# Eight FFN2 weight blocks loaded behind the first gate's blocks, and the gates' bias rows stacked in one product

## The chip, the cores and the metric

The kernel runs on the eight cores of one Trainium2 chip. Each core computes 128 of the 1024 tokens of the output; it reads the same weights as the others and its own stretch of the inputs, and the cores exchange nothing. The time is that of the slowest core in device microseconds, lower is better. The clock of TensorE (PE below) has two levels, 1.2 and 2.4 GHz, and the profile gives the granted clock of a stretch as a share of 2.4 GHz.

## The reference

One layer of a hybrid block: a first SwiGLU feed-forward (FFN1), then three branches from the same normalised rows h (an mLSTM, a sliding-window attention, a cross-attention into 256 memory tokens), each projected and scaled by a sigmoid gate, an output projection, and a second SwiGLU (FFN2). Cut to the lines that matter here:

```python
x = x + 0.5 * swiglu(rms_norm(x, ffn1_norm), ffn1_w_in, ffn1_w_out)
h = rms_norm(x, mix_norm)
(m_q, m_k, m_v, m_i, m_f, m_o, s_q, s_k, s_v, c_q, gate_pre) = split(h @ w_in)
y_a = sigmoid(m_o) * rms_norm(mlstm(m_q, m_k, m_v, ...))      # 4 heads
y_b = swa_sinks(s_q, s_k, s_v, sinks)                          # 8 heads, window 128
y_c = mem_attention(c_q, c_k, c_v)                             # 4 heads
g_a, g_b, g_c = split(sigmoid(gate_pre + b_gate))              # 3 x 1024 channels
merged = g_a * (y_a @ w_br_ml) + g_b * (y_b @ w_br_sw) + g_c * (y_c @ w_br_mx)
x = x + merged @ w_out
x = x + 0.5 * swiglu(rms_norm(x, ffn2_norm), ffn2_w_in, ffn2_w_out)
```

## The kernel before

Every core first computes FFN1 and h for all tokens up to its own 128 (padded to 1024), since the mLSTM needs the state that the earlier tokens leave; from there on it works on its own 128 tokens only. The weights come as one stream of blocks of 128 x 1024 values (512 KB). All of these loads are issued by one queue, SyncE's (SP), in the order of the table `LOAD_ORDER`; each waits for the semaphore that says that its place in memory is free, and the ones behind it wait with it. The wait and the issue are in `load`, line 833. Blocks before FFN2's go round four buffers, `raw0` to `raw3`. FFN2's 66 blocks go round 21 buffers: the same four and `raw4` to `raw20`. `raw4` to `raw11` lie where `h_hi` and `h_lo`, the rows of h, were; `raw12` and up lie in memory of the branches.

Where precision asks for it, a product is made of three passes over fp32r operands (`passes`, lines 925 to 927): a weight block in `raw` is rounded to a high part by ScalarE (`split_hi`, line 638) and the rest is made by GpSimd or VectorE (`split_lo`, line 648). The parts lie in four places, named `unit_his`, `third_hi` and `fourth_hi` in the trace (two of the four are parts of `unit_his`), and `_los`/`_lo` for the rests. A place is free when PE is done with the block that had it. The last of every four gate blocks is not split and is multiplied as plain fp32 (line 1308).

The stages that matter, in the order of PE's program, with the names of the blocks:

- own projections (`own_group`, line 1198, and line 1234 for SV): blocks CQ, SK, SQ, SV, MQ, MO, multiplied straight from `raw`;
- the state (`turned_state(0..3)`, lines 925 to 927 with `kw_hi`): the turned rows of h times the weighted keys. Each of the four calls reads two of the eight row groups of h and ends with one count of `state_full`;
- V: four blocks V0 to V3, split, used by lines 925 to 927 and 1281 to 1283; their last matmul brings the semaphore `block_done` to `B_V + 4`;
- gates: six groups (`gate_group(g)`) of four blocks, called G0 to G23 here; each group begins with the bias (line 1299), then three split blocks and a plain one. Between the groups stand pieces of the attentions and of the mLSTM;
- branches (line 1418, blocks BR), output projection (line 1443, blocks OUT), and FFN2 (blocks F0 to F65).

In the gate stage each split block's load waits until the block four earlier in the ring has been split, and its splitting waits until PE is done with the split block four earlier. Thirteen FFN2 blocks, F0 to F12, are loaded ahead of the rest: table `EARLY` says behind which gate block each goes. F0 to F7 wait until all of V is done:

```python
elif n >= B_FFN2:
    sp.wait_ge(block_done, B_V + 4)
    sp.wait_ge(h_own_ready, 1)
```

The bias of a gate group is added by two products of six rows: `sel_r` (six rows, each with ones in its own group's 128 columns) picks row g of `bg_hi` and of `bg_lo`, the two parts of the 6 x 512 biases. ScalarE issues the small DMAs of `sel` and `bg` in its own queue (lines 1718 and 1719) and rounds `sel_r` and `bg_hi` (1762, 1763), VectorE makes `bg_lo` (2251).

Of the kernel before, what the change touches and what calls it, by code (L numbers as in the profile page):

```python
# [20 lines left out]
F32R = mybir.dt.float32r  # L21
I32 = mybir.dt.int32
ALU = mybir.AluOpType
ACT = mybir.ActivationFunctionType
# [3 lines left out]
P = 128  # L28
# [3 lines left out]
HT = T // 2  # L32
# [14 lines left out]
MXH = 4  # L47
NGATE = 6
EPS = 1e-6
SCRATCH = 1024  # L50
LINE = 1024
GRAIN = 32
# [14 lines left out]
B_V = B_MO + 4  # L67
B_GATE = B_V + 4
B_BR = B_GATE + 4 * NGATE
B_OUT = B_BR + 12  # L70
B_FFN2 = B_OUT + 8
# [188 lines left out]


LOAD_ORDER = [*range(B_OUT + 8)]
EARLY = (1, 3, 5, 7, 9, 11, 13, 15, 17, 19, 20, 22, 38)
for _j, _after in enumerate(EARLY):
    LOAD_ORDER.insert(LOAD_ORDER.index(B_GATE + _after) + 1, B_FFN2 + _j)
LOAD_ORDER += range(B_FFN2 + len(EARLY), NB)
assert sorted(LOAD_ORDER) == [*range(NB)]

# [9 lines left out]
def build(nc, xT, xrows, memT, pos, ceil_d, neg_d, wts, cols_d, const_d, sel_d, bg_d, out):  # L278
    with ExitStack() as top:
# [90 lines left out]
        eh.close()  # L370

        eo, sb = era("left")
        sel_r = sb("sel_r", [NGATE, NGATE * P], F32R)[:, :]
        bg_hi, bg_lo = (sb(n, [NGATE, HT], F32R)[:, :] for n in ("bg_hi", "bg_lo"))
        raw += [sb(f"raw{RAWS + i}", [P, 1024]) for i in range(RAWS_OWN)]


# [50 lines left out]
        r1.close()  # L428

        r2, sb = era("right")  # L430
        sel = sb("sel", [NGATE, 8 * P])
        bg = sb("bg", [NGATE, HT])
        negrow = sb("negrow", [1, 2 * P])
        q_mx = sb("q_mx", [P, 4, P])
        q_sw = sb("q_sw", [P, 4, P])
# [368 lines left out]
        @block.sync  # L804
        def _(sp):
            def load_first(m):

                if m >= RAWS:
                    sp.wait_ge(*first_split(m - RAWS))
                sp.dma_start(raw[m % RAWS][:, :], wts[m]).then_inc(raw_loaded[m % RAWS], 16)  # L810

            def load(n):

                if n >= B_FFN2 + RAWS + RAWS2:
                    m = n - RAWS - RAWS2
                    sp.wait_ge(*(split_signal(m) if is_split(m) else (block_done, m + 1)))
                elif n >= B_FFN2 + RAWS2:
                    sp.wait_ge(block_done, B_FFN2)
                elif n >= B_FFN2 + RAWS_OWN:

                    for signal in (((block_done, B_V + 4),), ((block_done, B_V + 4),), (mx_scores,), (mx_out,),
                                   (y_a_done,))[min(n - B_FFN2 - RAWS_OWN, 4)]:
                        sp.wait_ge(*signal)
                elif n >= B_FFN2:

                    sp.wait_ge(block_done, B_V + 4)
                    sp.wait_ge(h_own_ready, 1)
                elif n >= RAWS:
                    m = n - RAWS
                    sp.wait_ge(*(split_signal(m) if is_split(m) else (block_done, m + 1)))  # L830
                else:
                    sp.wait_ge(*first_split(FIRST + n - RAWS))
                sp.dma_start(raw_of(n)[:, :], wts[FIRST + n]).then_inc(raw_loaded[raw_slot(n)], 16)

            def load_rows(j):
                sp.dma_start(x_rows[:, j, :], xrows[j]).then_inc(x_in[j], 16)

            sp.dma_start(cols[:, :], cols_d).then_inc(cols_in, 16)
            for r in range(4):
                load_rows(ROWS[r])  # L840
            for tile in range(2):
                load_first(tile_block(tile, A_ROWS))
            for r in range(4, NT):
                load_rows(ROWS[r])
            for tile in range(2):
                load_first(tile_block(tile, B_ROWS))
            sp.wait_ge(hs_filled, len(FILLS))
            for k in range(KD):
                sp.dma_start(x1[:, k, :], xT[:, k, :]).then_inc(x_in[k], 16)
            for m in range(RAWS, FIRST):  # L850
                load_first(m)
            sp.wait_ge(unit_done, UNIT["in", NF - 1, P5] + 1)
            sp.dma_start(cst[:, :], const_d).then_inc(const_in, 16)
            for n in range(RAWS):
                load(n)

            sp.wait_ge(u_ready, len(U_READY))
            sp.dma_start(memx[:, :, :], memT).then_inc(cols_in, 16)
            for n in LOAD_ORDER[RAWS:]:
                load(n)  # L860
            for i in range(2):
                sp.wait_ge(y_ready, i + 1)
                sp.dma_start(out[:, half(i)], y_out[:, half(i)]).then_inc(out_done, 16)
            sp.wait_ge(out_done, 32)
# [57 lines left out]
        def _(pe):  # L922
# [205 lines left out]
            n = B_K + 2  # L1128
# [161 lines left out]
            def gate_group(g):  # L1290
                dst = bank[g % 2]
                if g >= 2:
                    pe.wait_ge(gate_done, g - 1)
                else:
                    pe.wait_ge((state_split, cst_ready)[g], 1)
                if g == 0:
                    pe.wait_ge(own_scaled, 2)
                for part in (bg_hi, bg_lo):
                    pe.matmul(dst, sel_r[:, g * P:(g + 1) * P], part, start=part is bg_hi, stop=False)
                for b in range(4):  # L1300
                    n = B_GATE + 4 * g + b
                    pe.wait_ge(*(split_signal(n) if is_split(n) else loaded(n)))
                    for c in range(2):
                        k = 2 * b + c
                        if is_split(n):
                            mm = passes(dst, o_hi[:, k, :], o_lo[:, k, :], *row_weight(n, c), False, False)
                        else:
                            mm = pe.matmul(dst, own[:, k, :], raw_of(n)[:, half(c)], start=False, stop=c == 1)  # L1308
                    mm.then_inc(block_done, 1)
# [186 lines left out]
        def _(act):  # L1496
# [263 lines left out]
            round_state(2)  # L1760
            round_state(3)
            act.activation(sel_r, sel[:, 0:NGATE * P], ACT.Copy).then_inc(own_hi, 1)
            act.activation(bg_hi, bg[:, :], ACT.Copy).then_inc(own_hi, 1)
            act_splits(act, *G(0, 0, 4))

            def gate(g):
# [86 lines left out]
        def _(dve):  # L1853
# [394 lines left out]
            split_state(2)  # L2248
            split_state(3)
            dve.wait_ge(own_hi, 3)  # L2250
            dve.tensor_tensor(bg_lo, bg[:, :], bg_hi, ALU.subtract).then_inc(own_scaled, 1)
            dve_splits(dve, *G(0, 0, 2))

            dve.wait_ge(block_done, B_V + 4)
# [135 lines left out]
                dve.scalar_tensor_tensor(y_out[:, half(t)], bank[6 + t], 0.5, x_tok[:, half(t)], ALU.mult, ALU.add).then_inc(y_ready, 1)  # L2390


def constants():

    c = np.zeros((P, NCONST), np.float32)
    i = np.arange(P)
    c[:, C_ONE:C_ONE + P] = 1.0
    c[:, C_BLK:C_BLK + P] = (i[:, None] // 64 == i[None, :] // 64)
    for o in (0, 64):
        for d in range(8):  # L2400
            c[o + d + 8, C_PERM + o + d] = -1.0
            c[o + d, C_PERM + o + d + 8] = 1.0
    c[:, C_MASK:C_MASK + P] = (i[:, None] <= i[None, :])
    c[:, C_BLK2:C_BLK2 + 2] = (i[:, None] // 64 == np.arange(2)[None, :])

    s = np.zeros((NGATE, 8 * P), np.float32)
    for r in range(NGATE):
        s[r, r * P:(r + 1) * P] = 1.0
    for h in range(MLH):
        s[h, 6 * P + h * 64:6 * P + (h + 1) * 64] = 1.0  # L2410
    return c, s


def weight_stream(w):
# [122 lines left out]
```

## Time and profile before

| | before |
|---|---|
| median of 3 runs | 1035.38 us (1034.43 to 1110.65) |
| the profiled execution, its own time | 1034.18 us |
| its span on the slowest core, core 1 | 1032.4 us |
| spans of the eight cores | 1023.9 to 1032.4 us |
| PE, busy share of the span | 97% |
| VectorE / ScalarE / GpSimd (DVE / ACT / POOL) | 72% / 43% / 57% |
| DMA: moved | 119.84 MB, 116 GB/s over the span |

The busy shares are averages over stages with different limits. The profiled execution's own time is 1.8 us above its span (what lies around the first and the last instruction) and 1.2 us under the median.

### The profile page before, as it was taken

Reading aid. Unit: us, or ns where it says so; the run is one execution under the profiler, and the core shown is the slowest. Engines: PE = TensorE matmul, PEld = TensorE weight load, DVE = VectorE, ACT = ScalarE, POOL = GpSimd, SP = SyncE. Lnnn points to the kernel's source line nnn. Section 1 sums busy time; section 2 is a strip of 40 time slices with the busy share of each in tenths; the row PEclk is TensorE's granted clock in tenths of the full one; section 3 lists DMA queues with packets and bytes.
Section 4 is the critical chain, followed back from the end, with each engine's and each line's share of the span. In section 5 each row is a group of like instructions: output and inputs, shape, how many; then the busy total and the mean of one; then the engine's idle time right before and its main releaser. Section 6 shows DMA issues by size and latency. Waiting matters only on the chain.

```text
span 1032.4 us, 12690 instructions; the slowest of 8 cores (1023.9 to 1032.4 us)
## 1 busy us (share of the span) xinstructions
PE 997.8 (97%) x4666; PEld 806.2 (78%) x4666; DVE 747.2 (72%) x782; ACT 444.0 (43%) x690; POOL 590.3 (57%) x402
## 2 busy tenths in 40 slices
PE   4899999999999999999999999999999979999998
PEld 3678788888888888888888888778899847636887
DVE  4987768585959778685859588889949343456997
ACT  6543132424333342424333343554645156426775
POOL 2677387887877877878878878678404022000000
PEclk8999999999999999999999999999999888999999
DMA  7332021121111121121211111312364086689992
GB/s 248 121 124 82 0 77 47 41 82 41 63 62 41 49 74 42 48 75 41 83 41 62 62 42 52 143 41 66 99 211 162 28 297 250 239 292 332 338 326 120
DMA packets 33072, 119.84 MB, mean 116 GB/s; under 512 B 3681, under 2 KB 3938, under 8 KB 32882
## 3 DMA queue, kind: packets, MB, share of 16 engines
q1 hardware_dynamic: 32832, 118.87, 34.7%
q8 instruction: 38, 0.62, 0.2%
q10 hardware_dynamic: 178, 0.15, 0.1%
q14 instruction: 24, 0.20, 0.1%
HBM read 118.48 MB, written 0.52 MB: 115 GB/s over the span
## 4 chain that ended last, share of the span: by engine, by line
PE 87%; DVE 5%; DMA 3%; issue 2%; POOL 1%; ACT 1%; SPq 0%; ACTq 0%; DVEq 0%; POOLq 0%
PE pair L972 12%; PE pair L973 12%; PE pair L974 12%; PE pair L925 7%; PE pair L927 7%; PE pair L926 7%; PE pair L1055 6%; PE pair L1056 6%; PE pair L1054 6%; DMA raw<-in_weights 3%; PE pair L1198 3%; PE pair L1418 2%; PE pair L1443 1%; PE pair L1308 1%; PE pair L1152 1%
## 5 line engine op out<-in xcount | busy, mean ns | idle before, releaser
L972 PE MATMUL pair<-hs_hi,unit_his 128*128 128x512 f32 x616 | 243.5, 395 | 8.7 <-DVE hs_lo L1942 3.7
L973 PE MATMUL pair<-hs_lo,unit_his 128*128 128x512 f32 x616 | 242.0, 393 | 0.0
L974 PE MATMUL pair<-hs_hi,unit_los 128*128 128x512 f32 x616 | 242.0, 393 | 0.0
L1885 DVE SCALAR_TENSOR_TENSOR x<-pair,x 128x1024 f32<-128x1024 f32 x126 | 154.3, 1224 | 15.5
L749 POOL TENSOR_TENSOR unit_los<-raw,unit_his 128x512 fp32r<-128x512 f32 x101 | 140.5, 1393 | 33.8 <-ACT unit_his L745 33.0
L972 PEld LDWEIGHTS pair<-hs_hi,unit_his 128*128 128x128 f32 x616 | 116.9, 190 | 36.9 <-DVE hs_lo L1942 5.7
L974 PEld LDWEIGHTS pair<-hs_hi,unit_los 128*128 128x128 f32 x616 | 117.0, 190 | 24.6
L973 PEld LDWEIGHTS pair<-hs_lo,unit_his 128*128 128x128 f32 x616 | 117.0, 190 | 23.9
L745 ACT ACTIVATE unit_his<-raw 128x512 fp32r<-128x512 f32 x101 | 63.5, 631 | 93.8 <-PE pair L974 75.3
L749 POOL TENSOR_TENSOR unit_los<-keep,unit_his 128x512 fp32r<-128x512 f32 x60 | 91.2, 1520 | 21.6 <-ACT unit_his L745 21.6
L745 ACT ACTIVATE unit_his<-keep 128x512 fp32r<-128x512 f32 x60 | 38.1, 635 | 150.8 <-POOL keep L734 82.5
L745 ACT ACTIVATE unit_his<-unit_sums 128x512 fp32r<-128x512 f32 x62 | 39.2, 635 | 144.5 <-POOL unit_sums L734 144.5
L1054 PE MATMUL pair<-us_hi,unit_his 128*128 128x512 f32 x252 | 98.0, 389 | 0.0
L1055 PE MATMUL pair<-us_lo,unit_his 128*128 128x512 f32 x252 | 98.0, 389 | 0.0
L1056 PE MATMUL pair<-us_hi,unit_los 128*128 128x512 f32 x252 | 98.0, 389 | 0.0
L749 POOL TENSOR_TENSOR unit_los<-unit_sums,unit_his 128x512 fp32r<-128x512 f32 x62 | 94.4, 1523 | 0.5 <-ACT unit_his L745 0.4
L1958 DVE TENSOR_TENSOR uf<-pair,uf 128x512 f32<-128x512 f32 x88 | 60.3, 688 | 43.3 <-PE pair L974 41.9
L734 POOL TENSOR_TENSOR unit_sums<-raw 128x512 f32<-128x512 f32 x31 | 40.5, 1307 | 71.7 <-PE pair L1056 45.8
L2003 DVE TENSOR_TENSOR us_lo<-uf,us_hi 128x512 fp32r<-128x512 f32 x35 | 51.2, 1491 | 7.9 <-ACT us_hi L1580 7.9
L2003 DVE TENSOR_TENSOR us_lo<-us_sums,us_hi 128x512 fp32r<-128x512 f32 x36 | 56.2, 1580 | 0.1
L1054 PEld LDWEIGHTS pair<-us_hi,unit_his 128*128 128x128 f32 x252 | 47.3, 188 | 9.9
L1055 PEld LDWEIGHTS pair<-us_lo,unit_his 128*128 128x128 f32 x252 | 47.3, 188 | 9.8
(489 smaller groups left out, 2014.3 us busy)
## 6 DMA issues: line engine op xcount, KB each, us to landing
raw<-in_weights SPq DMA_DIRECT2D x207, 512.0 KB, 5.2
x<-in_xrows SPq DMA_DIRECT2D x8, 512.0 KB, 12.4
x<-in_xT SPq DMA_DIRECT2D x8, 512.0 KB, 9.8
memx<-in_memT SPq DMA_DIRECT2D x1, 1024.0 KB, 5.7
out_x<-y_out SPq DMA_DIRECT2D x2, 256.0 KB, 2.0
cst<-in_constants SPq DMA_DIRECT2D x1, 257.0 KB
cols<-in_columns SPq DMA_DIRECT2D x1, 98.0 KB, 2.9
pt_mx<-in_pos ACTq DMA_DIRECT2D x1, 96.0 KB
```

Source lines behind the costliest of these rows:

```text
L745: eng.activation(unit_slot(j)[0], unit_whole(j), ACT.Copy).then_inc(unit_hi, 1)
L749: eng.tensor_tensor(unit_slot(j)[1], unit_whole(j), unit_slot(j)[0], ALU.subtract).then_inc(unit_ready, 1)
L925: pe.matmul(dst, w_hi, m_hi, start=first, stop=False)
L926: pe.matmul(dst, w_hi, m_lo, start=False, stop=False)
L972: pe.matmul(dst, hi[:, w], hs_hi[:, i, k, :], start=k == 0 and i not in CHAINED, stop=False, skip_group_check=True)
L973: pe.matmul(dst, hi[:, w], hs_lo[:, i, k, :], start=False, stop=False, skip_group_check=True)
L974: return pe.matmul(dst, lo[:, w], hs_hi[:, i, k, :], start=False, stop=k == 3, skip_group_check=True)
L1054: pe.matmul(dst, hi[:, w], us_hi[:, i, :], start=i not in OUT_CHAINED, stop=False, skip_group_check=True)
L1055: pe.matmul(dst, hi[:, w], us_lo[:, i, :], start=False, stop=False, skip_group_check=True)
L1056: mm = pe.matmul(dst, lo[:, w], us_hi[:, i, :], start=False, stop=True, skip_group_check=True)
L1885: dve.scalar_tensor_tensor(xs, pair[b][:, :].rearrange("p (d t) -> p d t", d=2), -0.5 if i == P7 else 0.5, xs, ALU.mult, ALU.add).then_inc ...
L2003: dve.tensor_tensor(us_lo[:, i, :], u_whole(c, i)[0], us_hi[:, i, :], ALU.subtract).then_inc(u_ready, 1)
```

## The change

`EARLY` is rewritten: F0 to F7 stand right behind G3, where they stood behind G1, G3, G5, ... G15; F8 to F11 go behind G5, G7, G12 and G20, where they stood behind G17, G19, G20 and G22; F12 stays. F0 to F7 no longer wait for V but for the state: for the count of `state_full` which says that the rows of h in their place have been read. The biases become 38 rows: the same six rows stand at 0 to 5 and at 32 to 37 with zeros between (the selectors too). ScalarE rounds all 38 rows into `bg_r`, VectorE then writes the rests over rows 32 to 37, and one product adds both.

```diff
-EARLY = (1, 3, 5, 7, 9, 11, 13, 15, 17, 19, 20, 22, 38)
-for _j, _after in enumerate(EARLY):
-    LOAD_ORDER.insert(LOAD_ORDER.index(B_GATE + _after) + 1, B_FFN2 + _j)
+BIAS_AT = 32
+BIAS_ROWS = BIAS_AT + NGATE
+EARLY = (3, 3, 3, 3, 3, 3, 3, 3, 5, 7, 12, 20, 38)
+for _j in reversed(range(len(EARLY))):
+    LOAD_ORDER.insert(LOAD_ORDER.index(B_GATE + EARLY[_j]) + 1, B_FFN2 + _j)
...
-        sel_r = sb("sel_r", [NGATE, NGATE * P], F32R)[:, :]
-        bg_hi, bg_lo = (sb(n, [NGATE, HT], F32R)[:, :] for n in ("bg_hi", "bg_lo"))
+        sel_r = sb("sel_r", [BIAS_ROWS, NGATE * P], F32R)[:, :]
+        bg_r = sb("bg_r", [BIAS_ROWS, HT], F32R)[:, :]
+        sb("bg_r_edge", [P, HT])
...
-        sel = sb("sel", [NGATE, 8 * P])
-        bg = sb("bg", [NGATE, HT])
+        sel = sb("sel", [BIAS_ROWS, 8 * P])
+        bg = sb("bg", [BIAS_ROWS, HT])
...
-                    sp.wait_ge(block_done, B_V + 4)
+                    sp.wait_ge(state_full, min(2 + (n - B_FFN2) // 2, 4))
                     sp.wait_ge(h_own_ready, 1)
...
-                for part in (bg_hi, bg_lo):
-                    pe.matmul(dst, sel_r[:, g * P:(g + 1) * P], part, start=part is bg_hi, stop=False)
+                pe.matmul(dst, sel_r[:, g * P:(g + 1) * P], bg_r, start=True, stop=False)
...
-            act.activation(bg_hi, bg[:, :], ACT.Copy).then_inc(own_hi, 1)
+            act.activation(bg_r, bg[:, :], ACT.Copy).then_inc(own_hi, 1)
...
-            dve.tensor_tensor(bg_lo, bg[:, :], bg_hi, ALU.subtract).then_inc(own_scaled, 1)
+            dve.tensor_tensor(bg_r[BIAS_AT:BIAS_ROWS, :], bg[BIAS_AT:BIAS_ROWS, :], bg_r[BIAS_AT:BIAS_ROWS, :], ALU.subtract).then_inc(own_scaled, 1)
...
+def twice(rows):
+
+    out = np.zeros((BIAS_ROWS, rows.shape[1]), np.float32)
+    out[0:NGATE] = out[BIAS_AT:] = rows
+    return out
```

SP's queue around the first gate blocks, before. The first row is G1's load (buffer `raw2`), the next F0's (`raw4`), then G2 and G3, F1, G4 and G5, F2, G6:

```order
L833 DMA raw2<-in_weights 128x1024 [waits lo_by_pool]
L833 DMA raw4<-in_weights 128x1024 [waits h_own_ready,block_done]
L833 DMA raw3<-in_weights 128x1024 [waits lo_by_pool]
L833 DMA raw0<-in_weights 128x1024 [waits lo_by_pool]
L833 DMA raw5<-in_weights 128x1024 [waits h_own_ready,block_done]
L833 DMA raw1<-in_weights 128x1024 [waits lo_by_dve]
L833 DMA raw2<-in_weights 128x1024 [waits lo_by_dve]
L833 DMA raw6<-in_weights 128x1024 [waits h_own_ready,block_done]
L833 DMA raw3<-in_weights 128x1024 [waits lo_by_pool]
```

The same place after the change, from G2's load (`raw3`) to F8's (`raw12`); line 836 is line 833 of before:

```order
L836 DMA raw3<-in_weights 128x1024 [waits lo_by_pool]
L836 DMA raw0<-in_weights 128x1024 [waits lo_by_pool]
L836 DMA raw4<-in_weights 128x1024 [waits h_own_ready,state_full]
L836 DMA raw5<-in_weights 128x1024 [waits h_own_ready,state_full]
L836 DMA raw6<-in_weights 128x1024 [waits h_own_ready,state_full]
L836 DMA raw7<-in_weights 128x1024 [waits h_own_ready,state_full]
L836 DMA raw8<-in_weights 128x1024 [waits h_own_ready,state_full]
L836 DMA raw9<-in_weights 128x1024 [waits h_own_ready,state_full]
L836 DMA raw10<-in_weights 128x1024 [waits h_own_ready,state_full]
L836 DMA raw11<-in_weights 128x1024 [waits h_own_ready,state_full]
L836 DMA raw1<-in_weights 128x1024 [waits lo_by_dve]
L836 DMA raw2<-in_weights 128x1024 [waits lo_by_dve]
```

The loads of G2 and G3 have moved ahead of the wait for V (`block_done`), which now stands first at F8, behind G5; all eight loads F0 to F7 stand ahead of G4.

On PE the only difference is in the bias. Before, at the start of the first gate group:

```order
L1287 MATMUL pair3<-k_win,cst 128x192 [waits rq_rms,k_norm]
L1299 MATMUL pair0<-bg_hi,sel_r 128x512 [waits own_scaled,state_split]
L1299 MATMUL pair0<-bg_lo,sel_r 128x512
L925 MATMUL pair0<-unit_his,o_hi 128x512 [waits lo_by_dve]
L926 MATMUL pair0<-unit_los,o_hi 128x512
```

And after:

```order
L1290 MATMUL pair3<-k_win,cst 128x192 [waits rq_rms,k_norm]
L1301 MATMUL pair0<-bg_r,sel_r 128x512 [waits own_scaled,state_split]
L928 MATMUL pair0<-unit_his,o_hi 128x512 [waits lo_by_dve]
L929 MATMUL pair0<-unit_los,o_hi 128x512
L930 MATMUL pair0<-unit_his,o_lo 128x512
```

One of the two bias products is gone, here and in each of the other five groups.

## Rows read from the trace of the kernel before

**Rows 1.** The slowest core: span and mean granted clock.

```profile
core 1: 1032.4 us, clock 0.981
```

**Rows 2.** Waits of PE from 690 us on, core 1: total, times, longest.

```profile
PE pair L925 <- POOL third_lo L648: 5.7, 1, 5.7
```

**Rows 3.** The chain that ended last, core 1: start, us, what.

```profile
821.48 0.33 SPq L833
821.85 5.65 DMA raw<-in_weights
827.58 1.07 ACT third_hi L638
828.72 2.35 POOL third_lo L648
831.11 0.79 PE pair L925
...
834.03 3.11 PE pair L1308 x4
837.14 1.73 PE pair L1317 x8
...
842.43 0.23 PE pair L927
...
844.69 1.72 PE pair L1308 x4
...
861.49 0.87 PE pair L1353 x8
```

**Rows 4.** Waits of SP's queue, core 1, 760 to 960 us.

```profile
SPq L833 <- PE pair L1283: 33.7, 1, 33.7
```

**Rows 5.** Core 1: busy PE, PEld, DVE, ACT, POOL (count), clock, DMA share, GB/s.

```profile
825.00:832.00 7.00, 1.27 (x4) 0.80 (x3) 1.99 (x5) 1.06 (x1) 2.34 (x1) 0.85 1.01 377
832.00:840.00 8.00, 8.00 (x21) 4.68 (x20) 3.49 (x3) 4.94 (x5) 2.21 (x1) 0.71 0.62 207
960.00:980.00 20.00, 20.00 (x92) 16.44 (x91) 19.15 (x21) 14.48 (x20) 0.00 (x0) 1.00 1.00 341
```

**Rows 6.** Timeline, core 1: start, us, engine, line, instruction [idle before <-releaser].

```profile
789.59 2.42 POOL L648 TENSOR_TENSOR unit_los<-raw,unit_his 128x1024 fp32r<-128x1024 f32 x1
...
804.01 0.60 ACT L1747 ACTIVATE state_hi<-pair 128x512 fp32r<-128x512 f32 x1 [4.44 <-PE pair L927]
...
815.89 1.06 ACT L638 ACTIVATE fourth_hi<-raw 128x1024 fp32r<-128x1024 f32 x1 [1.74 <-PE pair L1283]
...
822.37 0.50 PE L925 MATMUL pair<-unit_his,o_hi 128*128 128x512 f32 x1
...
826.37 0.68 DVE L2272 TENSOR_TENSOR y_a<-y_a,cols 128x512 f32<-128x512 f32 x1
```

**Rows 7.** Timeline of DVE, core 1: first and last step of the window softmax.

```profile
851.80 1.22 DVE L2293 TENSOR_REDUCE m_sw<-pair 128x8 f32<-128x1024 f32 x1 [3.62 <-PE pair L1344]
...
859.40 1.23 DVE L2304 TENSOR_TENSOR p_sw<-p_sw,ri_sw 128x1024 f32<-128x1024 f32 x1
```

**Rows 8.** Waits of PE from 680 us on, core 0.

```profile
PE pair L925 <- POOL third_lo L648: 4.5, 1, 4.5
PE pair L1353 <- DVE p_sw L2304: 1.1, 1, 1.1
```

**Rows 9.** The page's DMA queues, whole span: packets, MB, share of 16 engines.

```profile
q1 hardware_dynamic: 32832, 118.87, 34.7%
```

**Rows 10.** Timeline near 760 us, core 1: sel's issue on ACT's queue; SV's first use.

```profile
759.59 0.43 ACTq L1718 DMA_DIRECT2D sel<-in_selectors  x1
...
766.59 0.28 PE L1234 MATMUL pair<-raw,work 128*128 128x128 f32 x1
```

**Rows 11.** The load of SV, core 1: its issue, and us until it had landed.

```profile
L833 SPq DMA_DIRECT2D raw<-in_weights x1: 328/328/328, 760.5 to 760.5; - x1
...
DMA to landing us min/median/max: 5.0/5.0/5.0
```

More of the change, by code:

```diff
@@ L2410, in constants @@
         s[h, 6 * P + h * 64:6 * P + (h + 1) * 64] = 1.0
-    return c, s
+    return c, twice(s)
 def weight_stream(w):
@@ L2526 @@
         "selectors": sel,
-        "gate_bias": np.ascontiguousarray(one["b_gate"].reshape(NGATE, HT)),
+        "gate_bias": twice(one["b_gate"].reshape(NGATE, HT)),
     }
```

## The prediction

> **What bounds the kernel now.** I read the spans of the cores first: they lie 8.5 us apart, and the slowest, core 1, had a mean clock of 0.981 [rows 1], so it spent some of its time at the lower level. The page says that PE is busy for 97% of the span, so what counts is where PE waits and where it runs at the lower clock. The list of PE's waits in the last third has one large entry: 5.7 us before a split gate block whose rest GpSimd makes, `third_lo` [rows 2]. On core 0 the same entry is 4.5 us [rows 8]. The chain shows what stands behind it: an issue of SP at 821.48, a transfer of 5.65 us, ScalarE's rounding of 1.07, GpSimd's 2.35, and PE at 831.11 [rows 3]. The block is G2. Why it was issued only at 821.48 stands in SP's own waits: one wait of 33.7 us for line 1283, the last products of V [rows 4]. That is F0's wait; G2 and G3 stand behind it in the queue though their buffers were long free: GpSimd was done with the rest of V3 at 789.59 + 2.42 = 792.0 [rows 6], with V2's before that. So the stall is one of order.
>
> It has a tail. In 825 to 832 us PE is busy 1.27 us of 7, and in 832 to 840 the granted clock is 0.71, so partly at the lower of its two levels [rows 5]. From 831.11 to 837.14 PE did G2's six passes and G3's two plain products [rows 3]. At full clock a pass takes 0.23 and the two products 1.72 [rows 3], together 6 x 0.233 + 1.72 = 3.1 us, against 6.0. The slow clock behind the stall costs another 2.9 us on core 1.
>
> Behind the gates PE is full: in 960 to 980 it is busy for 20.00 of 20 us at clock 1.00, while the DMA engines are at a share of 1.00 and DVE at 19.15 [rows 5]. What PE gains before FFN2 should therefore reach the end, if the transfers of FFN2 keep their distance. They are issued by PE's own progress and by the free buffers, so they move earlier with it; and the number of blocks loaded ahead stays 13.
>
> **The load order.** G2's load is issued once V2 has been split and G3's at 792.0 [rows 6]; both land before 800. F0 and F1 then wait for the second count of the state, F2 and F3 for the third, F4 to F7 for the fourth, which ScalarE's rounding followed at 804.01 [rows 6]. SP is free of them by about 809, if each issue takes 0.33 [rows 3] to three times that. At 341 GB/s [rows 5] a block of 524 KB takes 1.54 us, so four blocks from 804 on are in by about 810. G4 and G5 wait for the splits of G0 and G1 as before, and find an empty queue. F8 waits for V at 821.5 and has G6 behind it; G6's buffer comes free with G2's split at about the same time, so this costs nothing, and G6 is not needed before G4 and G5 are through.
>
> Is G2 in time? Its place comes free when PE is done with V2. The rounding of G1 began when V1 was done, at 815.89 [rows 6]; a V block is 2.8 us (V3 ends just before the 821.5 of SP's issue, 5.6 after it), so G2 can be rounded at 818.7. Add 1.14 until GpSimd starts and 2.35 [rows 3]: ready at 822.2. PE starts on G0 at 822.37 [rows 6] and needs G2 after twelve passes, 2.8 us later, at 825.2. The wait is gone with 3.0 us to spare: **-5.7 us**. The next that could be late is G4. Its rest is VectorE's, behind line 2272, which ends at 827.05 [rows 6]; one split on (about 1.25) it is ready at 828.3. PE would be at the second group at 825.2 + 1.4 (G2) + 1.8 (G3) + 1.73 (line 1317 [rows 3]) + 0.9 (the swap of line 1321, half of G3's pair) = 831.0. There are 2.7 us of cover; gone, each microsecond would cost one.
>
> The slow clock after the stall: **-2.9 us** if the idle stretch caused it. The bounds are 0 (the clock falls here anyway, as it does elsewhere in this stage) and -2.9; with no idle left I take the whole.
>
> **The bias.** The matrix rows of the product that stays go from 6 to 38, and its columns stay 512. A full product of 128 rows and 512 columns comes every 0.23 us at full clock [rows 3], so I price the one that goes at that, and the one that stays at no more than before. One product less in each of six groups is 6 x 0.23 = **-1.4 us**; at the lower clock each is twice that, so the other bound is -2.8. The rounding and the rest of the bias are as long as before: these engines go by columns, and the same columns stay.
>
> **What may be given back.** The window softmax runs beside the third gate group. From its start at 851.80 to its end at 859.40 + 1.23 = 860.63 it takes 8.8 us, and PE came for the result at 861.49 [rows 3, 7], only 0.9 us later, with part of the group at the lower clock. On core 0 PE waits 1.1 us here already [rows 8]. A PE that is faster here waits. I take **+0.5**, with 0 and +2.3 (half clock for a dozen passes recovered and lost again) as bounds.
>
> **The small DMAs.** `sel` grows from 24 to 152 KB and `bg` from 12 to 76. They are issued at 759.59 and just behind [rows 10], between the loads of SQ3 and SV. SV's was issued at 760.5, took 5.0 [rows 11] and was used at 766.59 [rows 10]: 1.1 us of cover. The 64 more rows are 64 more packets. A packet of q1 takes 0.347 x 16 x 1032.4 / 32,832 = 0.175 us of one engine [rows 9], so these take 11.2 us of engine time: 0.7 us on each of 16 engines, or 11.2 if one engine had them all. Below 1.1 nothing is lost. I take **+1.0** between 0 and +10.1, nearer the low end, because the weights' packets and these share the engines rather than queue behind one another.
>
> **The sum**, against the profiled execution's own 1034.2 us: 1034.2 - 5.7 - 2.9 - 1.4 + 0.5 + 1.0 = 1025.7, so **1026 us**. That execution was 1.2 us under the median of the runs; I leave this to the range.
>
> **The rivals.**
>
> *Stalls elsewhere (0.15).* The gain in the gates is taken back by the softmax wait at its upper bound and by clock that falls in another place: 1034.2 - 5.7 - 1.4 + 2.3 = 1029.4, and up to 1033 if G4 or the scores' softmax are late as well. For it: the 0.9 us of cover [rows 3, 7]. Against it: 2.7 us of cover at G4.
>
> *The stacked rows come on few engines (0.12).* If the 11.2 us of engine time fall on two of the sixteen, 5.6 each, then SV lands up to 5.6 late and PE waits 5.6 - 1.1 = 4.5 us near 767: 1025.7 - 1.0 + 4.5 = 1029.2, on every core. Against it: packets of two queues may alternate, which halves it. The Trainium skill (DMA: Bandwidth & Descriptors, section "Why a DMA increments its semaphore by 16 and not by 1") says that a DMA of this kind is spread over the largest number of engines up to 16 that divides its row count. By that rule 38 rows run on two engines and six rows ran on six. No row of the trace before shows how many there were.
>
> *More than the stall (0.10).* Five FFN2 transfers fewer run beside the gate blocks from G6 on, those land sooner, and the clock keeps its full level in groups where it fell: up to 5 us more, 1016 to 1021.
>
> *Slower (0.03).* G4 now stands behind all eight FFN2 loads. It is wanted from 821.5 on for rounding, and loads are let go from about 794. Nine blocks in 27.5 us is 3.1 us a block, twice the 1.54 above. Only if each took over 4 us (G4 in at 830 or later, then the rounding and VectorE's rest, and the same again at G5 and G6) would PE lose the 10 us it gains; the time would be 1036 to 1040. The 377 GB/s of 825 to 832 [rows 5], when all cores burst, speak against it.
>
> *The likeliest (0.60)* is the sum: 1022 to 1029, with the other cores gaining between 4.5 + 1.4 and core 1's 10.0.
>
> **How the numbers follow.** The five cases hold all of the chance. 1020 to 1031 takes in all of the likeliest, the few-engines case, most of the stalls and a little of the larger gain; it leaves out a good 0.15. About 2% of 1035 us, 21 us, is what a measurement of this kernel can tell from no change. Faster by over 2% (under 1014.7) needs more than the largest gain here: 0.03. Slower by over 2% (over 1056) needs a cause I do not see: 0.02. Within 2%: 0.95.
>
> **What would show each step.** In the new trace PE's wait for `third_lo` is gone and SP's long wait for line 1283 with it (right), or a wait of some other split stands there (wrong: G4). The first and second gate groups begin 9 us closer together, and the clock in the 10 us behind G2 is 1.00; if it is near 0.7, the 2.9 us were not the stall's. Line 1301 stands six times at the length that a bias product had. A wait of lines 1198 or 1234 for a DMA near 765 us, and a landing time of SV's load well over 5 us, shows the few engines. A wait of line 1353's successor for `p_sw` of 1 to 2 us shows what is given back. If the span from the first branch product to the end is longer than before, the gain did not pass through FFN2, and my reading of its stage is wrong.

## The result, and the profile after

| | before | after |
|---|---|---|
| median of the runs, on one chip | 1043.38 us (1032.09 to 1110.65, 8 runs) | 1026.4 us (1023.97 to 1044.74, 8 runs) |
| ratio after to before | | 0.993, 95% interval 0.991 to 0.995 |
| the profiled execution, its own time | 1034.18 us | 1029.81 us |
| spans of the eight cores | 1023.9 to 1032.4 us | 1014.6 to 1027.9 us |

Some runs of both medians were disturbed from outside the kernel; the ratio leaves them out, and so it, not the difference of the medians, is the size of the change: 0.7%, about 7 us (5 to 9). The kernel is a little faster, and by much less than the 2% that count as faster.

PE is still the engine that is full. The page of the kernel after, first the span with the rows of PE and of the clock in forty slices, then the two DMA queues that matter (packets, MB, share of 16 engines):

```profile
span 1027.9 us, 12678 instructions; the slowest of 8 cores (1014.6 to 1027.9 us)
...
PE 994.9 (97%) x4660; PEld 804.3 (78%) x4660; DVE 752.7 (73%) x782; ACT 443.4 (43%) x690; POOL 592.4 (58%) x402
...
PEclk9999999999999999999999999999999898999999
...
q1 hardware_dynamic: 32832, 118.87, 34.8%
...
q10 hardware_dynamic: 234, 0.35, 0.2%
```

PE has six products less (4660). The weights' queue is as it was [rows 9]. Queue q10, that of the small transfers, had this row before:

```profile
q10 hardware_dynamic: 178, 0.15, 0.1%
```

Now PE's waits from 690 us on, first on core 2, the slowest after, then on core 1, the slowest before:

```profile
core 2 of [0, 1, 2, 3, 4, 5, 6, 7], span 1027.9 us
engine line waited for: us in total, times, longest us
PE pair L1237 <- DMA raw<-in_weights: 3.1, 1, 3.1
...
core 1 of [0, 1, 2, 3, 4, 5, 6, 7], span 1016.9 us
engine line waited for: us in total, times, longest us
PE pair L1237 <- DMA raw<-in_weights: 2.4, 1, 2.4
PE pair L1355 <- DVE p_sw L2306: 1.4, 1, 1.4
```

The wait for `third_lo` [rows 2, 8] is on no core any more. On all eight there is one before line 1237, the first product of SV, of 1.1 to 3.1 us; before, only core 5 had one there, of 0.2 us. It is SV's load that is waited for. Its issue and landing, core 2:

```profile
L836 SPq DMA_DIRECT2D raw<-in_weights x1: 328/328/328, 758.6 to 758.6; - x1
...
DMA to landing us min/median/max: 9.3/9.3/9.3
```

9.3 us, where it was 5.0 on core 1 [rows 11]; in the mean over the cores 8.2 (7.3 to 9.3) for 5.5 (4.8 to 6.4). SP's waits after, core 2, 780 to 930 us, the largest:

```profile
SPq L836 <- PE pair L1310: 44.2, 6, 10.5
...
SPq L836 <- DVE unit_los L651: 12.9, 3, 9.6
```

The wait of 33.7 us [rows 4] is gone; the longest single one, 10.5 us, is now for a place of the gate blocks, as the order asks. G2's split on core 1 (GpSimd) and PE's first pass over it:

```profile
816.29 2.38 POOL L651 TENSOR_TENSOR third_lo<-raw,third_hi 128x1024 fp32r<-128x1024 f32 x1 [28.24 <-ACT third_hi L641]
...
821.46 0.39 PE L928 MATMUL pair<-third_hi,o_hi 128*128 128x512 f32 x1
```

Ready at 818.7 and used at 821.5. And the gate stage on core 1 in windows, first before, then after, with the granted clock third from the end:

```profile
840.00:848.00 8.00, 8.00 (x38) 4.96 (x38) 5.86 (x9) 4.42 (x10) 0.14 (x1) 1.00 1.03 340
848.00:856.00 8.00, 8.00 (x43) 5.20 (x40) 2.08 (x6) 6.07 (x9) 2.36 (x1) 0.65 0.94 348
856.00:864.00 8.00, 8.00 (x42) 6.23 (x41) 3.87 (x5) 7.97 (x20) 2.15 (x1) 0.93 0.28 86
864.00:872.00 8.00, 8.00 (x38) 5.83 (x36) 2.87 (x3) 3.22 (x4) 1.11 (x1) 1.00 0.89 352
872.00:880.00 8.00, 8.00 (x36) 5.39 (x35) 1.80 (x5) 4.65 (x6) 2.34 (x1) 0.85 0.77 272
```

```profile
826.00:834.00 8.00, 8.00 (x28) 4.93 (x28) 7.46 (x9) 4.88 (x11) 1.00 (x1) 1.00 0.90 321
834.00:842.00 8.00, 8.00 (x56) 5.18 (x55) 3.38 (x7) 5.84 (x9) 2.35 (x1) 1.00 0.86 293
842.00:850.00 8.00, 6.59 (x38) 4.87 (x37) 3.87 (x5) 7.97 (x21) 1.94 (x1) 1.00 0.46 122
850.00:858.00 8.00, 8.00 (x36) 5.55 (x35) 2.87 (x3) 4.49 (x6) 1.53 (x2) 1.00 0.54 178
```

Before, the clock fell again some 20 us behind the end of the stall, and once more some 45 us behind it, where PE had no idle time at all. After, it is full in these windows, through the 1.4 us of idle time in 842 to 850. Before, the gates took 71.3 to 74.7 us on the eight cores. After, four cores (1, 4, 5, 6) have gates of 61.0 to 61.4 us, the others of 63.3 to 64.2. The granted clock of the whole gate stage is 1.00 on cores 1 and 5 only, 0.97 on 4 and 6, and 0.92 to 0.95 on the other four: there falls of the clock are left. In the mean over the cores it went from 0.89 to 0.96.

The most useful table is one of stages, since the cores differ by 13 us while a stage is the same on all of them. Each stage runs from the first product of one line to that of another; mean over the eight cores, in us:

| | last transposes to SV | SV to key sums | key sums to first bias | gates | branches | output projection to end |
|---|---|---|---|---|---|---|
| before | 9.3 | 37.5 | 15.9 | 73.1 | 23.8 | 113.5 |
| after | 11.3 | 38.3 | 16.1 | 62.5 | 24.0 | 113.5 |

The gates give 10.6 us; 2.1 are lost before SV, 0.8 behind it, and 0.4 in the third stage and the branches: together 7.2 us. The ratio's 0.7% is as much, though it is of the slowest core and not of the mean. The third stage takes about 14.7, 16.3 or 17.9 us on a core in every kernel below, by how long the clock is at its lower level in it. Its mean lies between 15.5 and 16.9 us in these kernels, without an order that I could tie to a change, and is left out of what follows.

### The profile page after: what moved, and what is told of

It is laid out like the page before. It is cut to its first block, busy times and chain, and to the rows that moved or that the text cites. A ratio compares the mean times of both kernels' runs of the same rounds, so it can differ in the third digit from the quotient of the medians.

```text
span 1027.9 us, 12678 instructions; the slowest of 8 cores (1014.6 to 1027.9 us)
## 1 busy us (share of the span) xinstructions
PE 994.9 (97%) x4660; PEld 804.3 (78%) x4660; DVE 752.7 (73%) x782; ACT 443.4 (43%) x690; POOL 592.4 (58%) x402
## 4 chain that ended last, share of the span: by engine, by line
PE 85%; DVE 7%; DMA 4%; issue 2%; ACT 1%; SPq 0%; POOL 0%; DVEq 0%; ACTq 0%
PE pair L975 13%; PE pair L977 13%; PE pair L976 13%; PE pair L928 6%; PE pair L930 6%; PE pair L929 6%; PE pair L1057 6%; PE pair L1059 6%; PE pair L1058 6%; DMA raw<-in_weights 4%; PE pair L1201 1%; PE pair L1420 1%; PE pair L1310 1%; PE pair L1155 1%; PE pair L1445 1%
## 5 line engine op out<-in xcount | busy, mean ns | idle before, releaser
L1887 DVE SCALAR_TENSOR_TENSOR x<-pair,x 128x1024 f32<-128x1024 f32 x126 | 154.3, 1224 | 15.5
L976 PEld LDWEIGHTS pair<-hs_lo,unit_his 128*128 128x128 f32 x616 | 116.5, 189 | 23.8
L1059 PEld LDWEIGHTS pair<-us_hi,unit_los 128*128 128x128 f32 x252 | 47.3, 188 | 9.8
## 6 DMA issues: line engine op xcount, KB each, us to landing
x<-in_xrows SPq DMA_DIRECT2D x8, 512.0 KB, 11.4
```

Source lines behind the costliest of these rows:

```text
L976: pe.matmul(dst, hi[:, w], hs_lo[:, i, k, :], start=False, stop=False, skip_group_check=True)
L1059: mm = pe.matmul(dst, lo[:, w], us_hi[:, i, :], start=False, stop=True, skip_group_check=True)
L1887: dve.scalar_tensor_tensor(xs, pair[b][:, :].rearrange("p (d t) -> p d t", d=2), -0.5 if i == P7 else 0.5, xs, ALU.mult, ALU.add).then_inc ...
```

## The experiments

My theory after the result: SP's hold before V was the whole of the stall, and also kept the loads behind it late, which cost clock; the 38 rows cost what they do only by meeting SV's load. Rivals: that the gain comes from taking FFN2's transfers out of the gate stage; that SV is late because of the new order; that the bias saves more than it costs. The ratios below are to the kernel before on the same chip; the times are us, means over the cores, and of a kernel that was run twice the second run is shown.

| kernel | ratio (95%) | SV's load, mean (range) | to SV | SV to key sums | gates |
|---|---|---|---|---|---|
| before | 1 | 5.5 (4.8 to 6.4) | 9.3 | 37.5 | 73.1 |
| after | 0.993 (0.991 to 0.995) | 8.2 (7.3 to 9.3) | 11.3 | 38.3 | 62.5 |
| loads alone | 0.990 (0.989 to 0.991) | 5.3 (4.4 to 7.2) | 9.4 | 37.3 | 63.9 |
| bias alone | 1.001 (1.000 to 1.002) | 8.9 (8.0 to 9.6) | 12.1 | 37.9 | 70.7 |
| after, 48 rows | 0.990 (0.989 to 0.991) | 6.6 (5.8 to 7.4) | 9.8 | 37.5 | 62.6 |
| after, 41 rows | 0.996 (0.995 to 0.998) | 8.2 (6.2 to 9.2) | 11.4 | 43.4 | 62.0 |
| before, F0 behind G3 | 0.997 (0.995 to 0.999) | 5.1 (4.3 to 5.8) | 9.2 | 37.4 | 68.5 |
| loads alone, wait for V kept | 1.002 (0.996 to 1.008) | 5.1 (4.2 to 7.0) | 9.3 | 37.8 | 77.3 |
| before, wait for the state | 0.991 (0.989 to 0.992) | 4.9 (4.3 to 5.5) | 9.2 | 37.7 | 64.7 |
| after, small transfers later | 0.990 (0.988 to 0.992) | 4.8 (4.2 to 5.5) | 9.2 | 37.4 | 61.9 |

### The loads alone and the bias alone

The kernel before with `EARLY` and the wait of the change, and its own two bias products; and the kernel after with the old `EARLY` and the old wait.

```diff
-                    sp.wait_ge(block_done, B_V + 4)
+                    sp.wait_ge(state_full, min(2 + (n - B_FFN2) // 2, 4))
```

> The new load order and the waits for the state, with the biases as before (two products, six rows of selectors and biases). By the theory that the doubled rows hold up the load of SV: the wait at line 1234 falls from the 1.1 to 3.1 us of the changed kernel to that of before (0.2 us at most), the stretch from the turned rows to SV is 9.3 us again, and the gates are about 9 us shorter than before (the 10.6 less the bias products); the time is 9 to 10 us under before, a ratio of 0.990 to 0.991, so faster than the changed kernel by 1 to 3 us. By the rival that the loads themselves cost elsewhere what the gates gain: ratio 0.993 or more, and the stretch before SV stays long.

> The stacked biases alone, with the load order and waits of before. By the theory of the doubled rows: PE waits 1 to 3 us for SV's load on every core, with a little slow clock behind it, and gets 1.4 us back in the gates; the stall for third_lo stays at 4.4 to 6.7 us. The time is 1 to 2 us over before, ratio 1.001 to 1.002. By the rival that the waits for SV in the changed kernel come from chance or from the load order: 1 to 2 us under before, ratio 0.998 to 0.999.

Loads alone: a ratio of 0.990 for the whole change's 0.993, with intervals that just touch, and by the three stages of the table 1.6 us better (110.6 for 112.2). The gates are 63.9 us, and only core 1 waits for SV (1.0 us; its load took 7.2 there, for a reason that I don't know). Bias alone: 1035.37 against 1033.87, no difference that can be measured. It waits at both places, core 4:

```profile
core 4 of [0, 1, 2, 3, 4, 5, 6, 7], span 1029.0 us
engine line waited for: us in total, times, longest us
PE pair L928 <- POOL third_lo L651: 6.6, 1, 6.6
PE pair L1237 <- DMA raw<-in_weights: 3.4, 1, 3.4
```

So the late SV comes with the bias, not with the order. What the bias brings in the gates is 73.1 - 70.7 = 2.4 us by this pair and 63.9 - 62.5 = 1.4 by the other. Both hold differences of the clock: the mean granted clock of the gates was 0.89 against 0.91 in the first pair and 0.95 against 0.96 in the second. Two cores with the same clock and no idle time of PE in the stage show the products alone. The first is core 2 of a kernel with the old biases, the one called "before, wait for the state"; the second is core 6 of the kernel after:

```profile
816.00:878.20 62.20, 62.20 (x287) 43.05 (x287) 30.77 (x47) 38.67 (x62) 12.99 (x6) 0.97 0.76 258
...
818.50:879.60 61.10, 61.10 (x282) 42.45 (x282) 30.73 (x47) 38.44 (x62) 14.41 (x6) 0.97 0.62 215
```

That is 1.1 us for six products. What it costs before the key sums is 12.1 + 37.9 - 46.8 = 3.2 us, and in the change 2.9.

### 48 and 41 rows

The kernel after with ten, then three, further zero rows at the end of `sel` and `bg`; the products have 48 or 41 rows, and the six rests stand where they were.

```diff
-BIAS_ROWS = BIAS_AT + NGATE
+BIAS_END = BIAS_AT + NGATE
+BIAS_ROWS = 48
```

> The changed kernel with 48 rows of selectors and biases instead of 38 (the ten more are zero), so more bytes in the small DMAs and the same computation. By the theory that a DMA is spread over as many engines as divide its row count, 48 rows go over 16 engines: SV's load lands in 5 to 6 us again instead of 9, the wait for it is at most 0.3 us, and the time is 3 us under that of the changed kernel, ratio 0.990. By the rival that the bytes or the packets count, whatever the number of rows: the wait for SV grows by a quarter, ratio 0.993 to 0.994.

> The changed kernel with 41 rows instead of 38, a prime number; the three more are zero. By the theory of the divisors all of the small DMAs' rows run on one engine: 82 packets of 0.175 us are 14.4 us of it, against 6.7 on each of two. SV's load takes 12 us or more instead of 9, the wait for it is 5 us or more, and the rotation tables and the square of the queries, which wait for these DMAs at about 776 us, may wait too; the time is 3 to 8 us over the changed kernel, ratio 0.996 to 1.001. By the rival of bytes: an eighth more of them, nothing to be seen, ratio 0.993.

More rows and more bytes, and the wait shrinks: with 48 rows three cores don't wait for SV at all and the others 0.5 to 1.3 us; SV's load took 6.6 us in the mean, which is more than the 5 to 6 that I expected and than the 5.5 of before. The ratio is that of the loads alone. With 41 rows I had expected a load of 12 us and a wait of 5; SV's wait stays as after (at most 3.1 us), but something else is late, on five cores by 3.5 to 8.2 us. PE's waits on core 4, the step of DVE that was awaited, and the issue of `negrow`, the last of the small transfers, on ScalarE's queue:

```profile
PE pair L929 <- DVE pt_sw L2237: 8.1, 1, 8.1
PE pair L1356 <- DVE p_sw L2307: 1.4, 1, 1.4
PE pair L1238 <- DMA raw<-in_weights: 1.4, 1, 1.4
```

```profile
781.60 0.26 DVE L2212 CAST pt_mx<-pt_mx 128x192 f32<-128x192 int32 x1 [7.30 <-DMA negrow<-in_neg]
...
756.54 2.31 ACTq L1723 DMA_DIRECT2D negrow<-in_neg  x1
```

The small transfers were through at 781.6, 25 us after their issue; with 38 or 48 rows no instruction waits for them. An estimate from the 0.175 us a packet of the prediction [rows 9]: 82 rows on one DMA engine are 14.4 us of it, and with a weight packet between any two of them the double, 29. On two engines 76 rows are 6.7 and 13. The measured 25 lie between the one engine's two figures. SV's load, though, took 8.2 us in the mean with 41 rows as with 38. A picture that fits, argued and not shown: an engine that has both serves the two queues in turn, so a weight load that needs it is held up by about as many small packets as it has packets of its own there, whether one engine or two are taken; a longer small transfer makes more loads late, not one load later.

The rule that I had kept as a rival fits: the Trainium skill (DMA: Bandwidth & Descriptors, section "Why a DMA increments its semaphore by 16 and not by 1") says that such a transfer is spread over the largest number of engines up to 16 that divides its rows. By it 38 rows have two engines, 41 have one and 48 have sixteen. The order of the three kernels agrees (38: 1.1 to 3.1 us; 41: up to 3.1 and a second wait of up to 8.2 us; 48: up to 1.3 us). So do the packets of q10, which were 178 before and 234 after, and here with 48 and with 41 rows:

```profile
q10 hardware_dynamic: 282, 0.41, 0.2%
...
q10 hardware_dynamic: 238, 0.37, 0.1%
```

Take away the rows of `sel` and `bg` (12, 76, 96 and 82), and 166, 158, 186 and 156 are left. Take away once more, for each of the two transfers, the number of engines that the rule gives (6, 2, 16 and 1), and all four leave 154. So the trace fits one packet more for every engine that a transfer runs on, with the counts of the rule.

### The order without the new wait, and the new wait without the order

First the kernel before with F0 moved from ahead of G2 to behind G3 and nothing else, then the kernel before with all of the new order but the wait for V, then the kernel before with its order and the state's wait.

```diff
-EARLY = (1, 3, 5, 7, 9, 11, 13, 15, 17, 19, 20, 22, 38)
+EARLY = (3, 3, 5, 7, 9, 11, 13, 15, 17, 19, 20, 22, 38)
```

```diff
-EARLY = (1, 3, 5, 7, 9, 11, 13, 15, 17, 19, 20, 22, 38)
+EARLY = (3, 3, 3, 3, 3, 3, 3, 3, 5, 7, 12, 20, 38)
```

```diff
-                    sp.wait_ge(block_done, B_V + 4)
+                    sp.wait_ge(state_full, min(2 + (n - B_FFN2) // 2, 4))
```

> The kernel before with one change in the load order: F0 stands behind G3 instead of behind G1, so that the loads of G2 and G3 are let go before the wait for V; F0 to F12 stay spread among the gates and wait for V as before. By the theory that the gain is G2's being late and the clock behind it: the wait for third_lo is gone, the gates take 64 to 65 us (63.9 in the run with the new loads and old biases), ratio 0.990 to 0.991. By the rival that a good part of the gain comes from the FFN2 transfers leaving the gate stage: the wait is gone, but the gates take 67 us or more, ratio 0.993 to 0.995.

> The kernel before with the new load order, but F0 to F7 still wait for V. G2 and G3 are ahead of that wait, G4 is behind it and behind eight transfers. By the theory of SP's order the stall moves from G2 to G4: eight transfers of 1.54 us from 821.5 on, G4 lands near 836, is rounded and split by 839, while PE wants it at about 831: a wait of 6 to 9 us at the second gate group, with slow clock behind it, and the time is that of before within 2 us (ratio 0.998 to 1.002). By the rival that DMAs in flight share the engines, so that G4 does not come last: a wait of 3 us or less, ratio 0.993.

> The kernel before with the wait changed alone: F0 to F7 wait for the state instead of V, and stand where they stood, F0 behind G1, F1 behind G3, and so on. By the theory that only the wait for V in front of G2 matters: F0 goes at about 794 (second count of the state), G2 right behind it, long before PE wants it; the wait for third_lo is gone and the gates take 64 to 65 us, ratio 0.990 to 0.991, the same as with the new order. By the rival that the early burst itself is needed, because spread FFN2 loads take the gates' bandwidth: gates of 67 us, ratio 0.993 to 0.995.

The ratios of the first and the third had intervals that took in 1.00 (0.988 to 1.002 and 0.987 to 1.007). The stages were clearer: gates of 68.6 us with F0 behind G3, against the 63.9 of the loads alone. I read the 4.6 us between them as the price of FFN2's transfers among the gates'. The third kernel spoke against it: it alternates the same blocks, and its gates took 63.8 to 67.8 us on the eight cores, 65.4 in the mean. Both were measured again:

> The kernel before with one line changed: the FFN2 loads wait for the state's count instead of for V; load order and biases as before, so FFN2 blocks still alternate with the gates'. Theory A (the stall and its clock were all, and G2 is early in any order once SP isn't held): gates near 64.5 us, 8.5 under before, ratio 0.991 to 0.992. Theory B (the FFN2 transfers in the gate stage cost about 4 us of their own): gates at 67 to 68.5 us, ratio 0.995.

> The kernel before with F0's load moved from ahead of G2 to behind G3, and nothing else: the wait for V stays, F0 stands ahead of G4. Theory A (only SP's hold counts): G4 and what follows are issued late behind the wait for V, so small waits for unit_los or fourth_lo and some slow clock remain: gates at 68 to 69 us, ratio 0.995, and the one-line change of the state's wait beats it by 3 us or more. Theory B (FFN2 transfers among the gates' cost time): both of these kernels have the same gate time within 1 us, since both alternate FFN2 blocks with the gates'.

Gates of 64.7 against 68.5 us, ratios of 0.991 against 0.997. The one line gives 8.4 of the 9.2 us that all of the loads give. The new order adds 0.8, which is less than the cores of one kernel differ by (62.2 to 67.4 us with the state's wait alone). What F0 behind G3 leaves is the hold, seen in SP's waits (core 2), and behind it late gate blocks of the second group: every core waits for G6 (`fourth_lo`, 0.3 to 3.1 us), and three for G4 too (`unit_los`, 0.4 to 1.1), here core 5:

```profile
SPq L833 <- PE pair L1283: 29.3, 1, 29.3
```

```profile
PE pair L925 <- POOL fourth_lo L648: 3.0, 1, 3.0
...
PE pair L925 <- DVE unit_los L648: 1.1, 1, 1.1
```

The idle time brings the low clock with it (core 2 of this kernel; 5.10 of 8 us busy, then two windows at 0.71 and 0.58):

```profile
834.00:842.00 8.00, 5.10 (x10) 3.16 (x10) 6.34 (x7) 6.61 (x13) 2.41 (x1) 0.64 0.99 316
842.00:850.00 8.00, 8.00 (x46) 4.14 (x44) 1.68 (x2) 2.94 (x3) 2.34 (x1) 0.71 0.76 284
850.00:858.00 8.00, 8.00 (x22) 5.76 (x21) 2.70 (x9) 7.66 (x21) 0.00 (x0) 0.58 0.32 128
```

And the burst behind V shows what the new order is worth without the new wait. Core 3, PE's wait and ScalarE's rounding of G4:

```profile
PE pair L925 <- DVE unit_los L648: 11.8, 1, 11.8
```

```profile
836.80 1.06 ACT L638 ACTIVATE unit_his<-raw 128x1024 fp32r<-128x1024 f32 x1 [21.30 <-DMA raw<-in_weights]
```

Eight FFN2 blocks stand ahead of G4 and none may go before V is done: PE waits 7.6 to 11.8 us on every core, and the gates are 4.2 us longer than before.

### The small transfers later

The kernel after, with `sel` and `bg` issued by ScalarE behind its part of V's splits, some 28 us later:

```diff
-            act.dma_start(sel[:, :], sel_d).then_inc(own_in, 16)
-            act.dma_start(bg[:, :], bg_d).then_inc(own_in, 16)
...
+            act.dma_start(sel[:, :], sel_d).then_inc(const_in, 16)
+            act.dma_start(bg[:, :], bg_d).then_inc(const_in, 16)
```

> The changed kernel with 38 rows as it is, but the two DMAs of selectors and biases issued by ScalarE behind its roundings of V, at about 788 us instead of 755, and waited for ahead of the rounding of the selectors at 804; the rotation tables wait for the positions alone. By the theory that the doubled rows cost time only because they meet the load of SV: the wait at line 1237 is 0.3 us at most, the stretch to SV 9.3 us, the DMAs land by 797 while no block is wanted, and the time is 3 us under the changed kernel, ratio 0.989 to 0.990. By the rival that a slow two-engine DMA costs wherever it stands: G2, G3 or the rounding of the selectors is late, the stretch from the key sums to the gates grows, ratio 0.992 or more.

The first time this gave no ratio; the stages were 9.3, 37.4 and 61.9 us. Again:

> The changed kernel with the two small transfers (sel and bg, 38 rows each) issued by ScalarE some 28 us later, behind its part of V's splits, instead of between the weights' loads of SQ3 and SV; measured again for its ratio. Theory (the 38 rows cost only by meeting SV's load): the gates stay at 62 to 63 us, the time from the transposes to SV's first product goes from the changed kernel's 11.3 back to 9.3 us, and the clock behind it stays full, so 2 to 3 us under the changed kernel: ratio to before 0.989 (0.987 to 0.991). Rival (SV is late for another reason, or the late transfers disturb V or the gates): 11 us before SV or a new wait by own_scaled at the first bias product, ratio 0.993.

The same 38 rows and the same 234 packets of q10, hence the same few engines, and no loss: 9.2 us to SV, no wait there, SV's load back at 4.2 to 5.5 us, and 61.9 us of gates. By the three stages of the table it is 3.7 us better than the change (108.5 for 112.2) and 2.1 better than the loads alone; the ratio, 0.9896 (0.9877 to 0.9915), agrees with the first, with an interval that just touches the change's, and cannot tell the second. By the stages it is the best that I found; with the third stage, which took 16.9 us here for the change's 16.1, the 3.7 are 2.9. The output projection and FFN2 are not in question: 113.3 to 113.9 us in the mean in all kernels of the table.

## Why the prediction was right or wrong

The predicted 1026 us stands beside 1026.4, and the predicted decrease of 8.5 us beside 7.2 by the ratio. The agreement is in part luck. Two steps were off in opposite directions, the small transfers by 1.9 us and the clock by 1.6. And the sum was made for core 1, while the slowest core after is core 2.

- **The stall, -5.7: right.** The waits for `third_lo` were 4.4 to 6.7 us, 5.4 in the mean, and are zero. G2 was ready 2.8 us ahead of its use on core 1, against my 3.0. Moving just F0 away takes the wait away as well. The first two gate groups of core 1 begin 9.0 us apart, where it was 18.0, as forecast.
- **The slow clock behind it, -2.9: the place right, the size too small.** Core 1's gates went from 74.0 to 61.0 us. Without the stall (5.7) and the bias (1.1), and with 1.4 paid at `p_sw`, the clock gave 13.0 - 5.7 - 1.1 + 1.4 = 7.6 us there and 10.6 - 5.4 - 1.1 + 0.4 = 4.5 in the mean. I counted only the 6 us right behind the stall. A gain at the later falls was my rival at 0.10, with fewer transfers beside the gates as its cause. The falls did go in good part, but not for that cause: with the state's wait alone FFN2's blocks go on among the gates' (the DMA share of the gate stage is 0.74 in the mean over the cores, with the loads alone it is 0.59), and yet the clock of the stage is 0.95 in both and the gates take 64.7 and 63.9 us. What counts is that SP isn't held, for G4 and G6 as for G2. Why the clock falls where PE is busy throughout stays open.
- **The bias, -1.4: nearly right.** 63.9 - 62.5 is 1.4 us, but the clock has a part in it. At equal clock it is 1.1, or 0.18 us a product where I took 0.23.
- **Given back at `p_sw`, +0.5: right.** 1.4, 1.4, 1.0 and 0.3 us on four cores, 0.5 in the mean, where the kernel before waited 1.1 on one. The rival in which stalls elsewhere eat the gain didn't come.
- **The small transfers, +1.0: the step that failed.** The step took the delay near its low end. They cost 2.1 us before SV and 0.8 behind it, 2.9 in all. I had argued that packets which alternate make the delay small. Sharing was no protection: SV's load went from 5.5 to 8.2 us in the mean, when 1.1 was the cover on core 1 [rows 10, 11]. The rival with few engines, which I gave 0.12, is what happened; its price of 4.5 us at SV was too high, since it took SV's load as served behind all of the small packets. Half of its 5.6 us, which I had named, is 2.8, and SV's load was 2.7 longer.
- **G4 behind eight loads, the slower rival:** it didn't come, for the loads are let go from 794 us on. The run with the wait for V kept shows that the danger was real and what decides it.
- **The gain passes through FFN2: right.** 113.5 us before and after.

## What to carry to other kernels

Ask of every wait in a queue that issues loads in order what stands behind it: one wait that named a later event than its data needed held two loads whose places were free and made those behind them late, and replacing that one line brought nearly all of the gain, while the new order on top brought 0.8 us at most and without it cost 4.2. Small transfers with an awkward row count are not free because they are small; issue them where no load is awaited soon, or give them a row count that spreads. And weigh a change of several parts by parts: here the stacked bias cost 2.9 us where it gave 1.1, nearly a third of what the loads gave.

## What the runs showed of the hardware that I had not expected

Two transfers of 38 short rows each (152 and 76 KB) make a weight load of 512 KB that runs beside them land in 7.3 to 9.3 us rather than 4.8 to 6.4, while two of 48 rows, with more bytes, make it 5.8 to 7.4. The packets of a queue tell how many engines a transfer ran on: 38 rows brought 2 packets beyond the rows, 48 brought 16, 41 brought 1. A stall of 5.7 us in PE goes with falls of the granted clock up to 45 us later (0.65 and 0.85 on core 1, PE busy throughout). With the stall gone they are gone on this core, and the 1.4 us of idle time at `p_sw` was followed by no fall there; on six of the eight cores some fall is left in the gates, on four of them without any idle time of PE in the stage.
